# Layer 3 attention of a three-layer kernel: bias added in the VectorE pass that takes the minimum, with more score and turn banks

**Profiler page.** The page is one execution under the profiler, slowest core; times in us unless marked ns, Lnnn a source line. Parts: engine busy times, 40 slices in busy tenths (PEclk is TensorE's granted clock), DMA queues, the critical chain, the costliest instruction groups (busy, mean ns, idle before and its releaser), DMA issues.

```text
span 1300.8 us, 20188 instructions
## 1 busy us (share of the span) xinstructions
PE 1188.7 (91%) x7586; PEld 948.4 (73%) x7586; DVE 835.1 (64%) x1535; ACT 656.8 (50%) x1320; POOL 410.7 (32%) x228
## 2 busy tenths in 40 slices
PE   6699999999999899998999999999888898999886
PEld 2377787777877688886787787987676677776565
DVE  2453776767768327354787786468555765888865
ACT  3522455445456527633676677465546535444523
POOL 0533231213313626562000013155223245433541
PEclk9799999999999899998999999999999998999799
DMA  9440202221122511232202210412024015033101
GB/s 341 159 179 33 85 31 98 98 82 50 65 98 94 188 61 49 83 113 50 75 25 82 74 41 7 143 49 77 1 77 142 17 49 163 17 98 129 65 1 65
DMA packets 33803, 109.09 MB, mean 84 GB/s; under 512 B 4052, under 2 KB 6740, under 8 KB 33324
## 3 DMA queue, kind: packets, MB, share of 16 engines
q1 hardware_dynamic: 33708, 107.82, 24.6%
HBM read 102.97 MB, written 2.15 MB: 81 GB/s over the span
## 4 chain that ended last, share of the span: by engine, by line
PE 61%; DVE 19%; ACT 8%; issue 5%; DMA 3%; POOL 3%; SPq 1%; DVEq 0%; POOLq 0%; ACTq 0%
PE PS L581 26%; PE PS L564 11%; PE PS L687 7%; PE PS L675 6%; DMA AF<-wstream 3%; PE PS L932 2%; PE PS L615 2%; DVE AD L2073 2%; ACT AF L1158 2%; DVE AF L2105 2%; DVE AF L1755 1%; PE PS L918 1%; POOL AR L2196 1%; PE PS L723 1%; DVE AF L1613 1%
## 5 line engine op out<-in xcount | busy, mean ns | idle before, releaser
L581 PE MATMUL PS<-AR 128*128 128x512 f32 (+1 forms) x2304 | 475.3, 364 | 9.6 <-DVE AR L2010 2.1
L581 PEld LDWEIGHTS PS<-AR 128*128 128x128 f32 x2304 | 387.0, 191 | 85.4 <-issue 14.4
L2182 POOL TENSOR_TENSOR AR<-AF,AR 128x1024 fp32r<-128x1024 f32 x99 | 241.9, 2451 | 438.8 <-ACT AR L1020 438.3
L564 PE MATMUL PS<-AR 128*128 128x256 f32 (+4 forms) x1412 | 277.2, 336 | 23.3 <-issue 8.5
L564 PEld LDWEIGHTS PS<-AR 128*128 128x128 f32 (+1 forms) x1412 | 208.8, 193 | 59.1 <-issue 25.2
L1755 DVE TENSOR_REDUCE AF<-PS 128x1 f32<-128x512 f32 (+3 forms) x192 | 145.3, 757 | 131.2 <-PE PS L564 126.0
L1158 ACT ACTIVATE AF<-PS 128x512 f32<-128x512 f32 (+3 forms) x192 | 124.4, 648 | 81.1 <-PE PS L675 75.2
L1149 ACT ACTIVATE AF<-PS,AF 128x512 f32<-128x512 f32 (+3 forms) x192 | 141.1, 735 | 33.5 <-DVE AF L1757 32.8
L675 PE MATMUL PS<-AF 128*128 128x128 f32 x864 | 129.2, 276 | 31.4 <-ACT AF L1158 26.8
L675 PEld LDWEIGHTS PS<-AF 128*128 128x128 f32 x864 | 96.3, 140 | 65.1 <-issue 48.3
L1772 DVE TENSOR_SCALAR AF<-AF 128x512 f32<-128x512 f32 (+3 forms) x192 | 124.3, 647 | 6.7
(11 more groups left out here) (185 smaller groups left out, 1297.2 us busy)
## 6 DMA issues: line engine op xcount, KB each, us to landing
AF<-wstream SPq DMA_DIRECT2D x171, 512.0 KB, 4.9
AD<-rows SPq DMA_DIRECT2D x4, 1024.0 KB, 9.5
AF<-rpb_band SPq DMA_DIRECT2D x16, 224.0 KB, 4.2
AF<-x_in SPq DMA_DIRECT2D x2, 1024.0 KB, 9.2
out<-AF SPq DMA_DIRECT2D x16, 128.0 KB, 1.9
AF<-rope SPq DMA_DIRECT2D x2, 512.0 KB, 4.6
AF<-ctx_in SPq DMA_DIRECT2D x1, 1024.0 KB, 6.2
AR<-AR SPq DMA_DIRECT2D x16, 64.0 KB, 2.3
```

The lines of the kernel that those rows point to most:

```text
L564: mm = pe.matmul(out, stationary, moving, start=i == 0, stop=i == len(products) - 1)
L581: mm = pe.matmul(out[:, 0:t1 - t0], a, b, start=k == 0 and i == 0, stop=k == nk - 1 and i == 2)
L2182: pool.tensor_tensor(w[:, 1, :], RAW[:, c % N_RAW, :], w[:, 0, :].bitcast(F32), ALU.subtract).then_inc(lo_done, 1)
```

**Timings so far.**

| what | before |
|---|---|
| median time, us | 1302.39 |
| profiled execution, us | 1302.89 |
| its span, us | 1300.8 |
| PE busy, us (share) | 1188.7 (91%) |
| DVE busy | 835.1 (64%) |
| ACT busy | 656.8 (50%) |
| POOL busy | 410.7 (32%) |
| mean granted TensorE clock, of full speed | 0.976 |

**Computes.**

```python
qg = to_grid(q) * (NA_HEAD_DIM ** -0.5)
kg = kgrid[:, :, row_idx]
vg = vgrid[:, :, row_idx]
...
bias = rpb[:, dy[:, None, :, None], dx[None, :, None, :]]
s = jnp.einsum('bhrcd,bhrjkd->bhrcjk', qg, kg).astype(jnp.float32) + bias[None]
s = jnp.where(col_mask[:, None, :], s, -jnp.inf)
p = jax.nn.softmax(s.reshape(B, NA_HEADS, rows, GRID_W, kh * GRID_W), axis=-1).reshape(s.shape)
o = jnp.einsum('bhrcjk,bhrjkd->bhrcd', p, vg)
...
na_out = neighbourhood_attention(na_q, na_k, na_v, rpb) * jax.nn.silu(na_z)
qk = jax.nn.silu(centred_short_conv(jnp.concatenate([ml_q, ml_k], axis=-1), conv_w, conv_b))
...
return jnp.concatenate([na_out, ml_out], axis=-1) @ w_out
```

**Patch.** The bias stays float32 in one of two buffers, scaled and masked, and is added on VectorE: one tensor_tensor_reduce writes bias minus scaled scores into the score bank and takes its minimum, which is the exponential's bias (its scale becomes -1). Scores of C have three banks (0, 1, 2), turned probabilities two (4, 5), probabilities four buffers. Turns come two steps after their scores, values three. ScalarE does a step's turned copies and exponentials first and the projection's evacuation after them; VectorE does both minima ahead of the normalisations of the step before. The projections go alternately to banks 7 and 3, and the gate projection and D's q of head 0 are put into the first two steps of the last pair. D's values go to banks 0, 1, 2, 6, k of head 0 comes before the turned gates, and the convolution of q stands inside the gate chain. Loads of bias p wait for pair p - 2's minima, not for the low half of the bias.

```diff
@@ -75,8 +75,8 @@
     split("C.v0", "C.v1", "C.v3", "C.v2")
     for p in range(N_NA):
         split(f"C.q{p}", f"C.k{p}", f"C.z{p}")
-    split("D.gate", "D.v0", "D.v1", "D.v2", "D.v3")
-    for h in range(N_ML):
+    split("D.gate", "D.q0", "D.v0", "D.v1", "D.v2", "D.v3", "D.k0", "D.o0", "D.z0")
+    for h in range(1, N_ML):
         split(f"D.q{h}", f"D.k{h}", f"D.o{h}", f"D.z{h}")
     split(*[f"C.o{j}" for j in range(KD)], "C.p")
     return plan
@@ -169,14 +169,11 @@
         spread(f"C.v.{t}", "C.v0", "C.v1", "C.v2", "C.v3")
     for name in ("C.q0.x", "C.k0.x", "C.z0.x"):
         spread(name, name[:-2])
-    for p in range(1, N_NA):
-        for step in range(4):
-            for name in fillers_c(p, step):
-                alone(name, *filler_chunks(name))
-
-    spread("D.gate.x", "D.gate")
-    for t in range(QT):
-        spread(f"D.v.{t}", "D.v0", "D.v1", "D.v2", "D.v3")
+    for i, name in enumerate(name for p in range(1, N_NA + 1) for step in range(4) for name in fillers_c(p, step)):
+        task(name, (7, 3)[i % 2], *filler_chunks(name))
+
+    for t, b in enumerate((0, 1, 2, 6)):
+        task(f"D.v.{t}", b, "D.v0", "D.v1", "D.v2", "D.v3")
     order_d(lambda name, bank, *chunks: task(name, bank, *chunks))
     for part in range(2):
         task(f"E.stat.{part}", 4 + part)
...
@@ -209,6 +206,9 @@
 
 
 def fillers_c(p, step):
+
+    if p == N_NA:
+        return ["D.gate.x", "D.q0.x"][step:step + 1]
     return [f"C.q{p}.x", f"C.k{p}.x", f"C.z{p}.x"][step:step + 1]
 
 
...
@@ -232,9 +232,8 @@
     def project(h, what, bank):
         task(f"D.{what}{h}.x", bank, f"D.{what}{h}")
 
-    task("D.gcol", 6)
-    project(0, "q", 5)
     project(0, "k", 5)
+    task("D.gcol", 3)
     for h in range(N_ML):
         project(h, "o", 4)
         project(h, "z", 5)
...
@@ -381,14 +380,14 @@
         HC = OB
         KC, KCL = tiles(R2[:, 2048:], 2, 2, S), tiles(R2[:, 4096:], 2, 2, S)
         QC = tiles(R3, 2, 2, S)
-        BIAS = [[tiles(R1[:, 8192:], 2, 896), tiles(R1[:, 9984:], 2, 896)],
-                [tiles(R2, 2, 896), tiles(R3[:, 2048:], 2, 896)]]
+        BIAS_AT = [LOC_[:, 2048:3840], nc.alloc_sbuf_tensor_at("BIAS1", [P, 1792], F32, offset=AR_BASE + 4 * (12288 + 2048))]
+        BIAS = [tiles(ap, 2, 896) for ap in BIAS_AT]
         VC = tiles(LOC_, QT, S)
-        BRAW = tiles(LOC_[:, 2048:], 2, 14, GRID)
+        BRAW = [tiles(ap, 2, 14, GRID) for ap in BIAS_AT]
+        PROBC, PTC = tiles(PPT, 4, S), tiles(PPT[:, 2048:], 2, 2, S)
         ZB, ZT = LOC_[:, 3840:4352], LOC_[:, 4352:4864]
         DIAG = tiles(OGC_, 2, P)
         CMASK = OGC_[:, 256:320]
-        BRAW2 = tiles(LOC_[:, 2048:], 2, 896)
         VBC = tiles(OGC_[:, 320:], 2, S)
 
...
@@ -506,9 +505,8 @@
                     q = QC[:, p % 2, half, t * P:t * P + P]
                     d0 = (6 - 2 * t) * GRID
                     unit(c0=0, c1=S, segments=[
-                        (0, S, [(identR, BIAS[p % 2][a][:, half, d0:d0 + S]) for a in range(2)]
-                         + [(q, KC[:, p % 2, half, :]), (q, KCL[:, p % 2, half, :])])],
-                         scale=SCALE_A, sink=None, half=half,
+                        (0, S, [(q, KC[:, p % 2, half, :]), (q, KCL[:, p % 2, half, :])])],
+                         scale=SCALE_A, sink=None, half=half, bias=BIAS[p % 2][:, half, d0:d0 + S],
                          values=[VC[:, b, 64 * (2 * p + half):64 * (2 * p + half) + 64] for b in range(QT)],
                          o0=t * P, first=t == 0, layer="C", pair=p, pair_first=t == 0,
                          out=OG[:, p, :] if t == QT - 1 else None, width=S)
...
@@ -523,6 +521,22 @@
         def pair_scored(layer, p):
 
             return 2 * (start_of[layer] + per_pair[layer] * (p + 1))
+
+        def is_c(n):
+            return n >= 2 * B_END
+
+        def score_bank(n):
+
+            return bank[n % 3] if is_c(n) else SC[n % 2]
+
+        def probs(n):
+            return PROBC[:, n % 4] if is_c(n) else PROB[:, n % 2]
+
+        def turned_bank(n):
+            return bank[4 + n % 2] if is_c(n) else PTP
+
+        def turned_probs(m, h):
+            return PTC[:, m % 2, h] if is_c(2 * m) else PT[:, m % 2, h]
 
         def weight(name):
 
...
 
             def scores(n):
                 u = units[n]
+                ahead = 3 if is_c(n) else 2
                 if n >= 2:
-                    pe.wait_ge(exp_done, n - 1)
+                    pe.wait_ge(exp_done, n - ahead + 1)
                 for c0, width, products in u["segments"]:
-                    mm = sum_of(SC[n % 2][:, c0:c0 + width], products)
+                    mm = sum_of(score_bank(n)[:, c0:c0 + width], products)
                 mm.then_inc(s_ready, 1)
 
             def turn(n):
                 u = units[n]
                 pe.wait_ge(p_ready, n + 1)
                 if n >= 1:
-                    pe.wait_ge(pt_read, n)
+                    pe.wait_ge(pt_read, n - 1 if is_c(n) else n)
                 for i in range(len(u["values"])):
-                    mm = pe.transpose(PTP[:, i * P:i * P + P], PROB[:, n % 2, i * P:i * P + P], ident)
+                    mm = pe.transpose(turned_bank(n)[:, i * P:i * P + P], probs(n)[:, i * P:i * P + P], ident)
                 mm.then_inc(pt_ready, 1)
 
             def weigh_values(m):
...
@@ -685,28 +700,28 @@
                     for u in (a, b):
                         h = u["half"]
                         mm = pe.matmul(bank[6][64 * h:64 * h + 64, u["o0"]:u["o0"] + P], u["values"][i],
-                                       PT[:, m % 2, h, i * P:i * P + P], start=i == 0, stop=i == nk - 1,
+                                       turned_probs(m, h)[:, i * P:i * P + P], start=i == 0, stop=i == nk - 1,
                                        skip_group_check=True)
                 mm.then_inc(pv_done, 1)
 
-            def attend(m0, m1, pair_ready, fillers):
+            def attend(m0, m1, pair_ready, fillers, behind=1):
                 for b in (0, 1, 2, 3, 4, 5, 6, 7):
                     last = max((tasks[n][1] for n in opened if tasks[n][0] == b), default=0)
                     if last:
                         pe.wait_ge(acc_read[b], last)
-                for m in range(m0, m1 + 2):
+                for m in range(m0, m1 + behind + 1):
                     if m < m1:
                         if units[2 * m]["pair_first"]:
                             pair_ready(units[2 * m]["pair"])
                         scores(2 * m)
-                    if m0 <= m - 1 < m1:
-                        turn(2 * (m - 1))
+                    if m0 <= m - behind < m1:
+                        turn(2 * (m - behind))
                     if m < m1:
                         scores(2 * m + 1)
-                    if m0 <= m - 1 < m1:
-                        turn(2 * (m - 1) + 1)
-                    if m0 <= m - 2 < m1:
-                        weigh_values(m - 2)
+                    if m0 <= m - behind < m1:
+                        turn(2 * (m - behind) + 1)
+                    if m0 <= m - behind - 1 < m1:
+                        weigh_values(m - behind - 1)
                     if m < m1:
                         for name in fillers(m):
                             make(name)
...
@@ -885,13 +900,11 @@
 
             def ready_c(p):
                 pe.wait_ge(c_ready, p + 1)
-                pe.wait_ge(bias_lo, p + 1)
-
-            attend(B_END, C_END, ready_c,
-                   lambda m: fillers_c((m - B_END) // 4 + 1, (m - B_END) % 4) if (m - B_END) // 4 + 1 < N_NA else [])
-
-            project("D.gate.x", "D.gate", HC, 0, S)
+
+            attend(B_END, C_END, ready_c, lambda m: fillers_c((m - B_END) // 4 + 1, (m - B_END) % 4), 2)
+
             values_by_token("D", range(QT), range(4))
+            project("D.k0.x", "D.k0", HC, 0, S)
             out = acc_open("D.gcol")
             pe.wait_ge(gates_max, 1)
             for way in range(2):
@@ -899,8 +912,6 @@
                     at = 4 * (QT * way + j)
                     mm = pe.transpose(out[:, at:at + 4], ROWS[0:4, 0, way, j * P:j * P + P], ident[0:4, 0:4])
             acc_close(mm, "D.gcol")
-            project("D.q0.x", "D.q0", HC, 0, S)
-            project("D.k0.x", "D.k0", HC, 0, S)
             def head_matmul(name, ready, count, x):
 
                 out = acc_open(name)
...
+                if m >= 2:
+                    act.wait_ge(pv_done, m - 1)
+                act.activation(turned_probs(m, n % 2)[:, 0:w], turned_bank(n)[:, 0:w], ACT.Copy).then_inc(pt_read, 1)
+
             def attend(m0, m1, evacs):
-                def exps(n):
-                    u = units[n]
-                    act.wait_ge(nm_ready, n + 1)
-                    if n >= 2:
-                        act.wait_ge(pt_ready, n - 1)
-                    i = n % 4
-                    if u["sink"] is not None:
-                        act.activation(STAT[:, 3, i:i + 1], u["sink"], ACT.Exp, bias=STAT[:, 1, i:i + 1])
```

(174 more changed lines are left out.)

**Predicted.** TensorE was taken as the bound where the change acts, with VectorE nearly binding. Gains of 14 (bias matmuls), 13 (waits) and 4 us (after the attention) sum to 31: 1302.4 - 31 = 1271 us, 8 in 10 between 1258 and 1285.

**After the run.** New time over old: 1.0219, so slower.

The changed kernel takes 1330.55 us (median of four runs, 1328.66 to 1331.96), the kernel before 1301.82 us beside it. The ratio is 1.0219, 95% interval 1.0195 to 1.0243: slower by 28.7 us, where 31 us less was forecast.

The account below looks back on a forecast made before the run.

Parts of the forecast that it names:

- Bias matmuls off the scores: Attention C: 64 of 128 score matmuls go, 0.9 us off a step, 3.1 instead of 4.0 us, 14 us over 16 steps.
- The fused pass at about 0.75 us: VectorE in attention C: bias sum joins the pass reading scores, 689 ns before; two with normalisations under 3 us, nearly binding.
- Waits of scores and turns: Attention C: 5.6 us of score waits at pair heads and 10.4 us of turn waits for ScalarE; 13 us come back.
- the evacuations behind the exponentials: ScalarE in attention C: with a second turned bank and two tiles of distance, should mostly hide the turns' 10.4 us wait.
- the two gains: Attention C: 14 us from fewer bias matmuls and 13 us from waits of scores and turns.
- After the attention, 4 us net gained: The 58.5 us before the recurrence's first score: two 5.7 us projections move ahead, a convolution leaves the later path; 4 us net.
- a wait of some 4 us: After the attention: the VectorE gate chain, now with a convolution in it, may make TensorE wait some 4 us.
- The rival that was priced: Fused pass over two PSUM operands takes 2.5 us, VectorE binds every step at 6.5 us, about 1310 us; slower given 0.02.

**Why the forecast was wrong.**

**The main cause.** The change moved the evacuation of each projection (ScalarE's copy of the result out of its bank) behind the exponentials of the next step on ScalarE. The call that rounds the coming weights sits inside that evacuation and moved with it. ScalarE runs its program in order, so the weights were rounded only when the next step's scores, minima and exponentials were done, and TensorE waited 32.7 us in seven places for GpSimd's half of them. Shown from both sides: with the roundings alone put back in front the changed kernel takes 1297.1 us instead of 1330.55, and with the roundings alone put behind, the kernel before takes 1331.3 us instead of 1300.6. The Trainium skill says the same of the queues ("TensorE: Matmul & The Clock Gate", the table at its head: ScalarE's, VectorE's and GpSimd's are strict first-in first-out); the trace agrees, with ScalarE idle for 10.41 us through one of TensorE's projections while a rounding that needed nothing stood behind a wait.

**The second price, the clock.** After each of the seven waits the projection took 7.24 to 8.61 us instead of 5.73, together 14.2 us, and the granted clock from 905 to 1030 us was 0.84 instead of 0.98, so part of it ran at 1.2 GHz instead of 2.4. With most of the waits gone it was 0.97. "TensorE: Matmul & The Clock Gate" in the Trainium skill, section "HAM oscillation — how this bites in real kernels", describes such bursts of matmuls between waits that start at the low clock each time; the trace agrees. The prediction had no term for it.

**Step by step.**
- Bias matmuls off the scores, 0.9 us a step, 14 us in all: right. In the last pair a step without a projection went from 4.01 to 3.02 us, 16 us if all 16 steps gain as much.
- The fused pass at about 0.75 us in place of 0.69 with the negation gone: right in size; it took 0.71 us and a readout of 0.14 us, where maximum and negation took 0.69 and 0.15. That two of these with their normalisations need under 3 us came out (3.0 us), but only because a normalisation took 0.49 us; in the kernel before its mean was 0.90 us, with which the four passes and their small operations would need 3.8 us.
- Waits of scores and turns, 13 us to come back: the waits went from 5.6 + 10.4 to 2.8 us, with 4.1 us new at the values; with the small ones TensorE's idle time inside the attention but for the weights went from 19.4 to 6.8 us, 12.6 us, about what was said. **The step that failed** stands in the same sentence: the evacuations behind the exponentials were counted as a help in hiding these waits and their cost was put at nothing. It counted what the new order frees and did not ask what else the moved function does. What it cost was 32.7 us of waits and 14.2 us of slow projections, 46.9 us. The attention grew from 137.7 to 168.1 us, and 30.4 = 11.5 (two projections moved in) + 46.9 - 28 leaves some 28 us for the two gains, where 14 + 13 had been counted.
- After the attention, 4 us net gained and 11.4 us of projections moved away, so some 43 us to D's first scores instead of 58.5: wrong; 58.5 were measured. This is the second step that failed. The prediction followed the gate chain (VectorE's scans over the gates) only to TensorE, where it forecast a wait of some 4 us. That wait did not come: the chain ended 32.5 us after the attention, against 30.2 before, and TensorE's turned gates waited for nothing. But the chain has another follower. SyncE's program stores its rows by DMA and only then loads the next head's q weight, and in the changed kernel the first scores came to hang on that weight. The timeline of the changed kernel:

```profile
1077.80 23.90 PE L886 MATMUL PS<-AR 128*128 128x512 f32 x96 [6.62 <-POOL AR L2210]
...
1102.51 1.21 DVE L2100 TENSOR_TENSOR AF<-AF 4x1024 f32<-4x1024 f32 x1
...
1104.84 0.32 SPq L2402 DMA_DIRECT2D rows<-AF  x1
...
1108.89 19.83 SPq L2443 DMA_DIRECT2D AF<-wstream  x6
...
1112.22 12.93 PE L595 MATMUL PS<-AR 128*128 128x512 f32 x48 [4.50 <-POOL AR L2210]
...
1118.84 1.40 DVE L2111 CAST AR<-AD 128x512 fp32r<-128x512 f32 x1
1124.88 1.06 ACT L1031 ACTIVATE AR<-AF 128x1024 fp32r<-128x1024 f32 x1 [7.12 <-DMA AF<-wstream]
...
1126.02 2.35 POOL L2210 TENSOR_TENSOR AR<-AF,AR 128x1024 fp32r<-128x1024 f32 x1 [6.06 <-ACT AR L1031]
...
1128.32 1.27 POOL L2305 TENSOR_TENSOR AR<-AD,AR 128x512 fp32r<-128x512 f32 x1
...
1129.64 4.59 PE L578 MATMUL PS<-AR 128*128 128x512 f32 x12 [4.50 <-POOL AR L2305]
```

The chain ends at 1103.72, the rows are stored from 1104.84, the weight's load is issued at 1108.89, and ScalarE has the weight at 1124.88. The keys of head 0 are cast by 1120.24, but GpSimd makes their low half only at 1128.32, since the rounding of that weight stands ahead of it (in the kernel before that rounding was done 2.5 us before the keys were cast). So the first-scores time (1129.64) hangs on a weight that it does not use, and through it on the gate chain. The other two waits stand on GpSimd too: the gate projection used to run while the first weights of D's values were rounded, and with it moved forward TensorE waits 6.62 us there; the 4.50 us come at the next roundings, which in ScalarE's program stand behind its own wait for the chain and behind the evacuation of k's projection, itself late by the first wait. In TensorE's own time the stretch adds up so: the two projections that left had taken 5.7 + 7.4 us, the waits grew from 6.5 to 15.6 us, and the matmuls behind the two roundings took 3.8 us longer (23.90 us for 96 and 12.93 us for 48, at the rates before 21.92 and 11.07), so nearly nothing was left. But with GpSimd's order as it is the path above, from the chain through the DMA queue, sets the end also without them; TensorE is not on it. With the two waits nearly gone, in the kernel that also rounds these weights earlier and puts the keys' low half ahead of the weight, the first scores came after 44.5 us, and TensorE then stood 6.0 us at the second head's q projection, behind the same late weight. That this weight is what holds the stretch is read from the traces; no run loaded it earlier.

The misses add up: the attention ended up 46 us longer than forecast (168.1 against 137.7 + 11.4 - 27 = 122.1) and the next stretch 15.4 us, less 1.8 us that the attention began earlier, 59.6 us between 1271 and 1330.6.

**The rival that was priced.** The fused pass at 2.5 us, with a time of 1310 us, did not come: no run shows 2.5 us, the pass took 0.71. It also reads one operand from PSUM and the other, the bias, from SBUF. And the price was too high by its own numbers: 11 of the 16 steps hold a projection and so last 3.1 + 5.7 = 8.8 us, more than VectorE's 6.5; only five steps would grow by 3.4 us each, about 17 us and 1288 us as an estimate.

**Where the expected gain is.** With the roundings back in front, 3.5 us of the 31 are there in the medians (1297.1 against 1300.6), 10.2 in the profiled executions (1290.6 against 1300.8; this one was among the two fastest of ten, so it flatters). In the profiles the attention is 131.1 us, 18 us better than 137.7 + 11.5, and still has 11.2 us of waits for weights; together 29 us, so the 27 us counted for the attention were there to be had. The stretch behind it takes 57.5 us and gives nothing for two projections less. Rounding those weights earlier too shortened that stretch to 44.5 us and gained only 1.4 us in the median, for the time came back in front (VectorE's normalisations under GpSimd's work) and behind (the 6.0 us behind the late weight). Which order would give both, and whether loading that weight ahead of the gate rows would, was not tried.

**What to carry to other kernels.**

When a call is moved in one engine's order, list everything that it does, also the prefetching inside it: what another engine waits for belongs ahead of the waits for that other engine. Thinner steps do not only shorten the path, they take away the cover of every latency behind them, so ask for each load or conversion how much work is left to hide it. And work moved out of a gap leaves the gap: look for what it was hiding there. Follow a chain past the engine that you watch: here its result also went through a DMA queue, and what stood behind it in that queue was late as well.

**What the runs showed of the hardware.**

- In the changed kernel seven waits of TensorE of 4.05 to 5.34 us were each followed by 24 matmuls in 7.24 to 8.61 us instead of 5.73. This added 14.2 us to 32.7 us of waiting, so such a wait cost here nearly one and a half times its length. Shorter waits went either way: with the roundings in front, projections behind waits of 1.31 to 2.91 us took 5.70 to 5.72 us, while in the kernel with the later roundings moved too one took 8.53 us behind a wait of 1.90 us.
- A VectorE multiplication by a column, 128x512 float32 in SBUF, takes 0.49 us with GpSimd idle and 2.38 us while GpSimd subtracts 128x1024 tiles. "SBUF — State Buffer" in the Trainium skill, section "SBUF: two separate sides", tells of a port pair that these two engines hold in turn for whole instructions; the trace agrees, as the slow one is about as long as one GpSimd instruction (three of them took 7.34 us). The mean over the attention was 0.90 us in the kernel before and 0.49 us in the changed kernel, where the roundings fell into TensorE's waits.
- Adding a float32 bias from SBUF to scores in PSUM, writing them back and taking the minimum in one VectorE operation took 0.71 us for 128x512, as much as the maximum alone (0.69), with 0.14 us for the readout.
